# Prompt attention scores from whole fp32 operands in row tiles, in place of split operands

## The chip, the cores and the metric

The kernel runs on one core of one Trainium2 chip. The metric is the device time of one execution in microseconds. The matrix engine (TensorE) is called PE here, VectorE DVE, ScalarE ACT, GpSimd POOL and the engine that issues most DMAs SP. A matmul of PE is a pair of instructions: a weight load of the stationary operand (PEld in the profile) and the matmul itself, which streams the columns of the moving operand.

## The reference, cut to what matters

One step of a decoder layer: a combined input projection, two groups of attention heads, an output projection, and a gated MLP. The change lies in the attention over the prompt (1024 tokens, 64 channels to a head). For each of 8 heads of the dilated group, and for each of 8 heads of the sparse group, scores of a block of 128 queries against its keys are

```
s = jnp.einsum('bcnqhe,bcnkhe->bcnhqk', qc, kb) * SCALE        # dilated, one of three spans
s = jnp.einsum('bqgre,bige->bqgri', qg, kc) * SCALE            # sparse, compressed keys
s = jnp.einsum('bqgre,bqgke->bqgrk', qg, ks) * SCALE           # sparse, selected keys
s = jnp.einsum('bqgre,bkge->bqgrk', qg, kw) * SCALE            # sparse, window of 512
```

followed by a masked softmax and the product with the values. All data is fp32, and the contraction runs over the 64 channels.

## The kernel before, in words

The program has four stages, one after the other: `project`, `prepare` (compression of the sample's keys), `attend` (all attention, some 430 to 1003 us of the span) and `finish` (output projection and MLP). Only `attend` is changed.

`attend` makes 16 passes: passes 0 to 7 are the dilated heads (D passes below), 8 to 15 the sparse ones (N passes). A pass is a list of units, `ORDER_D` or `ORDER_N` (lines 1060 to 1062). A unit `d`, `l` or `w` with number j is the block of 128 queries j against its key blocks (`key_blocks`, line 1077): j + 1 blocks for `d` and `l`, at most five for `w`. A D pass has the eight `d` units, of 8, 7, 2, 1, 6, 5, 4 and 3 key blocks in this order, with one sample unit `sd` after the fourth. An N pass has eight `l` and eight `w` units, one unit `c` (compressed keys, 64 for each of eight query blocks) and three sample units (`sc`, `sl`, `sw`).

The work is written out by hand as a software pipeline. In stage s each engine does its part of unit s and of units before it: PE computes the scores of unit s (`qk`, line 1558), then turns the probabilities of unit s - 3 (`tr`, transposes through PE), then what the work plan puts there (`extra`: transposes of coming queries, keys, and sample keys), and multiplies probabilities with values for unit s - 4 (`pv`, every second unit). DVE adds the mask and takes the row minimum of unit s (`low`, line 1931), ACT takes the exponential a stage later, POOL scales the row (`norm`). [...]

PSUM has three banks for scores (`l_s`), four for everything that is transposed (`l_t`, the ring), and one for outputs. `score_banks` (line 1230) gives each unit one or two of the three banks, by width, and PE waits for DVE's mask of the unit that had them before (`S_PRIOR`, line 1561).

Before the change a score is made from split operands. ACT rounds queries and keys to a high part (fp32r), POOL subtracts to get the low part (`split`, lines 1479 and 1840), and the two parts lie side by side: queries as high and low (128 channels), keys once as high and low (`kA`) and once as low and high (`kB`). These are transposed through PE and copied out of PSUM by ACT and DVE in turn (`copy_out`, line 1761). A head's queries take 8 transposes and two copies (chunks `Q`), its keys 16 transposes and four copies (chunks `K`). The score matmuls contract over 128 rows: one against `kB`, one against `kA`, summed in PSUM, in pieces of up to 512 keys.

`work_plan` (line 1104) is the table that says in which stage each chunk is split (`split`) and turned (`turn`). Nothing in it depends on measured times.

Of the kernel before, what the change touches and what calls it, by code (L numbers as in the profile page):

```python
# [7 lines left out]
F32 = mybir.dt.float32  # L8
# [1095 lines left out]
def work_plan():  # L1104
# [5 lines left out]
    def q_at(p, s, chunks):  # L1110
        split[s].append(("Q", p))
        for n, x in enumerate(chunks):
            turn[x].append(("Q", p, n))

    def k_at(m, s, chunks, s_v):
# [16 lines left out]
    k_at(8, z - 1, (z, z + 1, z + 2, z + 3), z + 1)  # L1132
    k_at(9, z + 4, (z + 5, z + 6, z + 7, z + 8), z + 6)
    split[z + 6].append(("C", 0))
    turn[z + 8].append(("C", 0))
    for p in range(HB, PASSES):
        z = base(p)
        if p + 1 < PASSES:
            q_at(p + 1, z + 3, (z + 8, z + 12))
# [4 lines left out]
        if p in (HB + 2, HB + 3):  # L1144
            k_at(p, z + 2, (z + 5, z + 6, z + 7, z + 9), z + 4)
# [83 lines left out]

def score_banks():  # L1230
# [30 lines left out]
RING = 4  # L1261
E_SLOTS = 4
# [7 lines left out]
def attend(nc, t, o, scratch, const, b, past_out, held):  # L1270
# [7 lines left out]
    with ExitStack() as ctx:  # L1278
        sb = lambda name, shape, dt=F32: ctx.enter_context(nc.sbuf_tensor(name, shape, dt))
        sem = lambda name: ctx.enter_context(nc.semaphore(name))  # L1280
        late = sb("l_late", [P, 2 * SEQ], F32R)
        late_v = sb("l_late_v", [P, 2, TILES, E])
        ident_r = sb("l_ident_r", [P, P], F32R)
        q_split = sb("l_q_split", [P, TILES, 2 * E], F32R)
        k_split = sb("l_k_split", [P, TILES, 3 * E], F32R)
        c_split = sb("l_c_split", [NS, GA, 3 * E], F32R)
        v_held = [sb(f"l_v{k}", [P, TILES, E])[:] for k in range(3)] + [late_v[:, 0]]
        kA = [sb(f"l_kA{k}", [P, SEQ], F32R)[:] for k in range(3)] + [late[:, 0:SEQ]]
        kB = [sb(f"l_kB{k}", [P, SEQ], F32R)[:] for k in range(3)] + [late[:, SEQ:2 * SEQ]]
        qT = [sb(f"l_qT{k}", [P, SEQ], F32R) for k in range(2)]  # L1290
        kc_AB = sb("l_kc_AB", [P, GA, 2, NS], F32R)
# [35 lines left out]
        ident_made, zeroed, tails = sem("l_ident_made"), sem("l_zeroed"), sem("l_tails")  # L1327
# [1377 lines left out]
```

## Time and profile before

| | us |
|---|---|
| median of three runs | 1935.98 (1935.62 to 1936.65) |
| the profiled execution, its own time | 1935.82 |
| its span, first to last instruction | 1933.9 |
| attention, first score matmul to the last output copy | 435.66 to 1003 |
| one D pass (the third, from one large POOL row to the next) | 24.38 |
| one N pass (the second, from `w` 7 to `w` 7) | 44.89 |

The profile is one execution. A row of the timeline gives start and duration in us, engine, source line, operation, the tensors written and read, the part of the array in use (rows x columns, as 128\*64), and how many equal instructions are merged. A matmul's duration includes its way through the array, so successive matmuls overlap in the rows; the pace is read from one start to the next. An fp32 matmul of the program appears as two instructions, an fp32r one and a transpose as one. A bracket is the time that the engine stood idle before the row, and what released it.

### The profile page before, as it was taken

To read this page: it belongs to the slowest core of one execution; us is meant where nothing else is said; L and a number is where in the kernel's file an instruction comes from. 1 tells how busy PE (TensorE), PEld (TensorE's weight loads), DVE (VectorE), ACT (ScalarE), POOL (GpSimd) and SP (SyncE) were. 2 spreads that over 40 slices of the span, in tenths; PEclk is the share of its full clock that TensorE was granted. 3 is DMA by queue.
4 is the path that set the end of the run, shared out by engine and by line. 5 is a ranking of instruction groups with operands and counts; after the bars stand their busy time and mean duration, and the time that the engine had idled before them with its cause. 6 is when DMAs were issued, how large, how long until landed. Compare 5 with 4: busy or idle time off the path is not lost. (4 is left out here: it accounts for less than half of the span.)

```text
span 1933.9 us, 31434 instructions
## 1 busy us (share of the span) xinstructions
PE 1822.0 (94%) x12115; PEld 1537.8 (80%) x12115; DVE 1043.3 (54%) x2536; ACT 755.9 (39%) x1583; POOL 263.4 (14%) x344
## 2 busy tenths in 40 slices
PE   7999998989999899999868999999999999999998
PEld 6777777877777666666646889989989989989987
DVE  6577885236666666666654344444444444444345
ACT  6444442116776656655543232212213213213211
POOL 1000000003444444444420000000000000000000
PEclk9999998989999999999988999999999999999999
DMA  6333233315665322222335223123123113112202
GB/s 229 103 128 134 71 109 115 132 45 145 175 174 161 108 92 90 90 92 85 105 99 168 77 79 106 47 66 109 44 66 109 44 66 109 44 66 92 83 23 97
DMA packets 172124, 192.30 MB, mean 99 GB/s; under 512 B 55351, under 2 KB 138551, under 8 KB 169705
## 3 DMA queue, kind: packets, MB, share of 16 engines
q1 hardware_dynamic: 169634, 175.70, 29.1%
q0 software_dynamic: 2352, 14.73, 2.2%
q8 instruction: 92, 1.51, 0.3%
q14 instruction: 46, 0.37, 0.1%
HBM read 168.72 MB, written 59.81 MB: 118 GB/s over the span
## 5 line engine op out<-in xcount | busy, mean ns | idle before, releaser
L2356 PE MATMUL o_py<-f_h_hi,m_gu_hi 128*128 128x384 f32 (+1 forms) x1056 | 196.6, 328 | 0.5 <-DVE m_gu_lo L2540 0.5
L2356 PE MATMUL o_py<-f_h_hi,m_gu_lo 128*128 128x384 f32 (+1 forms) x1056 | 195.2, 327 | 0.0
L2356 PE MATMUL o_py<-f_h_lo,m_gu_hi 128*128 128x384 f32 (+1 forms) x1056 | 195.2, 327 | 0.0
L1929 DVE CUSTOM_DVE_ANT_0 l_e<-l_s,k_masks 128x1024 f32<-128x1024 f32 (+3 forms) x192 | 138.5, 721 | 101.9 <-PE l_s L1574 100.7
L2356 PEld LDWEIGHTS o_py<-f_h_hi,m_gu_hi 128*128 128x128 f32 x1056 | 176.6, 188 | 10.8 <-issue 8.1
L1874 ACT ACTIVATE l_e<-l_e,l_nmin 128x640 f32<-128x640 f32 (+11 forms) x224 | 168.9, 754 | 32.5 <-DVE l_nmin L1929 30.8
L2356 PEld LDWEIGHTS o_py<-f_h_lo,m_gu_hi 128*128 128x128 f32 x1056 | 176.8, 188 | 0.0
L2356 PEld LDWEIGHTS o_py<-f_h_hi,m_gu_lo 128*128 128x128 f32 x1056 | 176.8, 188 | 0.0
L2591 DVE SCALAR_TENSOR_TENSOR a_kv_nat<-m_ext,m_taps,a_kv_nat 128x384 f32<-128x384 f32 (+1 forms) x66 | 37.9, 574 | 170.1 <-ACT m_ext L2479 157.1
L2478 ACT ACTIVATE a_kv_nat<-o_py,m_taps 128x384 f32<-128x384 f32 (+1 forms) x33 | 21.6, 654 | 272.5 <-PE o_py L2356 272.5
L1614 PE MATMUL l_t<-k_ident,l_e 128*128 128x128 f32 x816 | 123.7, 277 | 0.2 <-DVE l_pT L1926 0.2
L2591 DVE SCALAR_TENSOR_TENSOR m_conv<-m_ext,m_taps,m_conv 128x384 f32<-128x384 f32 (+1 forms) x66 | 37.9, 574 | 158.9 <-ACT m_ext L2479 83.3
L1521 POOL TENSOR_SCALAR l_e<-l_e,l_rtot,a_gate_p 128x640 f32<-128x640 f32 (+7 forms) x128 | 100.0, 782 | 163.4 <-DVE l_rtot L1985 163.3
L1661 PE MATMUL l_o<-l_pT,l_v 128*64 128x256 f32 x784 | 102.3, 389 | 12.3 <-DVE l_acc L2081 9.4
L2579 DVE TENSOR_TENSOR f_x<-o_ph,f_x 128x512 f32<-128x512 f32 x125 | 85.2, 689 | 49.0 <-PE o_ph L2380 40.7
L1838 ACT ACTIVATE l_pT<-l_t 128x512 f32<-128x512 f32 (+2 forms) x144 | 67.0, 465 | 106.6 <-PE l_t L1614 104.9
L1573 PE MATMUL l_s<-l_kB,l_qT 128*128 128x512 f32 (+1 forms) x240 | 96.1, 401 | 13.1 <-DVE l_nmin L1929 12.4
L2478 ACT ACTIVATE m_conv<-o_py,m_taps 128x384 f32<-128x384 f32 (+1 forms) x33 | 21.6, 653 | 208.2 <-PE o_py L2356 208.2
L1614 PEld LDWEIGHTS l_t<-k_ident,l_e 128*128 128x128 f32 x816 | 92.9, 140 | 10.8 <-issue 4.4
L435 PE MATMUL p_pz<-p_whi,p_xhi 128*128 128x512 f32 (+3 forms) x360 | 85.0, 380 | 9.7 <-DVE p_xlo L465 7.9
L2380 PE MATMUL o_ph<-m_wd_lo,m_g_hi 128*128 128x512 f32 x236 | 93.5, 396 | 0.0
L2380 PE MATMUL o_ph<-m_wd_hi,m_g_hi 128*128 128x512 f32 x236 | 93.4, 396 | 0.0
(311 smaller groups left out, 3653.3 us busy)
## 6 DMA issues: line engine op xcount, KB each, us to landing
m_raw_gu<-in_w_gate SPq DMA_DIRECT2D x22, 512.0 KB, 3.9
m_raw_gu<-in_w_up SPq DMA_DIRECT2D x22, 512.0 KB, 5.2
m_raw_d<-in_w_down SPq DMA_DIRECT2D x11, 1024.0 KB, 4.8
k_first<-in_w_in SPq DMA_DIRECT2D x4, 2048.0 KB, 9.4
a_kd_k<-in_state_dil SPq DMA_DIRECT2D x8, 1024.0 KB, 8.2
a_kd_v<-in_state_dil SPq DMA_DIRECT2D x8, 1024.0 KB, 8.1
a_kd_k<-in_cache_slc SPq DMA_DIRECT2D x128, 64.0 KB, 1.8
out_dil_prompt<-p_z SPq DMA_DIRECT2D x16, 256.0 KB
```

What stands on the lines that cost most here:

```text
L435: last = nc.tensor.matmul(pz[slot][0:r, 0:wd], xs[:, slot, c, 0:r], ws[G % 2][:, c, 0:wd], start=(j == 0 and c == 0), stop=(j == 2 and c = ...
L1521: nc.gpsimd.tensor_scalar(e, e, rtot[:, k:k + 1], g, ALU.mult, ALU.mult).then_inc(normed, 1)
L1573: nc.tensor.matmul(dst, lhs, kB[slot_of(m)][:, c:c + w], start=True, stop=False)
L1614: last = nc.tensor.transpose(dst[:, x * P:(x + 1) * P], e_ring[:, k, (blk - a) * P:(blk - a + 1) * P], ident[:])
L1661: last = nc.tensor.matmul(o_ps[half, 0:2 * P], v[:, blk, :], pT[:, n % 2, x, :], start=(first and x < 2), stop=(kind != "l" and x >= len(b ...
L1838: copy = lambda dst, src: nc.scalar.activation(dst, src, ACT.Copy)
L1874: nc.scalar.activation(e, e, ACT.Exp, bias=nmin[0:r, k:k + 1], scale=-1.0, accum_out=total[0:r, k:k + 1]).then_inc(exped, 1)
L1929: return nc.vector.tensor_tensor_reduce(out=dst, in0=src, in1=m, scale=1.0, scalar=CLAMP, op0=ALU.add, op1=ALU.min, accum_out=low)
L2356: last = nc.tensor.matmul(bank[q % 2][:, 0:w], ws[k][:, m, c, :], hs[:, c, t0:t0 + w], start=(j == 0 and c == 0), stop=(j == 2 and c == KC ...
L2380: last = nc.tensor.matmul(down_bank(i, d), a[:, k, tile * P:(tile + 1) * P], w[:, k, half * HALF:(half + 1) * HALF], start=(n == 0), stop= ...
L2579: nc.vector.tensor_tensor(xs, down_bank(i, d), xs, ALU.add).then_inc(d_added, 1)
L2591: ins = nc.vector.scalar_tensor_tensor(out=cv, in0=taps_at[n], scalar=taps[:, 2 * i + k, n:n + 1], in1=cv, op0=ALU.mult, op1=ALU.add)
```

## The change

Queries and keys are no longer split. The buffers hold whole fp32 operands of 64 channels, each twice: in partitions 0 to 63 and again in 64 to 127 (`qT`, `kT`). A score is then one fp32 matmul over 64 rows of the array. A unit of more than four key blocks is cut in two (`first_half`): the first half of its blocks in rows 0 to 63, the rest in rows 64 to 127, each into its own PSUM bank, side by side around the bank border. A unit of up to four blocks takes rows 0 to 63 alone. The unit `c` alternates the two row halves over its eight matmuls and now gets two banks.

Queries are transposed straight from the loaded tensor, two blocks at a time (4 transposes to a head), and a chunk is copied out in four pieces of 64 partitions x 256; keys take 8 transposes of 64 columns in two chunks, each copied twice (64 x 512). ACT's rounding copies and POOL's subtractions of Q and K are gone, and those of the compressed keys; the values of the compressed branch are split as before. SP's loads of coming queries and keys wait for the transposes now, not for the splits.

```diff
     def k_at(m, chunks, s_v):
-        split[s].append(("K", m))
         split[s_v].append(("V", m))
...
         if p + 1 < HB:
-            k_at(p + 1, z + 1, (z + 4, z + 5, z + 6, z + 7), z + 6)
+            k_at(p + 1, (z + 4, z + 6), z + 6)
...
+def first_half(u):
+    kind, p, j = UNITS[u]
+    if kind == "c":
+        return TILES // 2 * NS
+    if kind in "dlw":
+        a, z = key_blocks(kind, j)
+        return (z - a) // 2 * P if z - a > 4 else 0
+    return 0
...
-        n = -(-width(u) // 512)
+        n = 2 if first_half(u) else -(-width(u) // 512)
...
-                    lhs = qT[p % 2][:, j * P:(j + 1) * P]
-                    for c in range(a * P, z * P, 512):
-                        w = min(512, z * P - c)
-                        dst = out[:, c - a * P:c - a * P + w]
-                        nc.tensor.matmul(dst, lhs, kB[slot_of(m)][:, c:c + w], start=True, stop=False)
-                        last = nc.tensor.matmul(dst, lhs, kA[slot_of(m)][:, c:c + w], start=False, stop=True)
-                    last.then_inc(s_filled, 1)
+                    tok, keys = slice(j * P, (j + 1) * P), kT[slot_of(m)]
+                    w0, w = first_half(u), (z - a) * P
+                    if w0:
+                        nc.tensor.matmul(out[:, 0:w0], qT[p % 2][0:E, tok], keys[0:E, a * P:a * P + w0], start=True, stop=True)
+                    hp = slice(E, 2 * E) if w0 else slice(0, E)
+                    nc.tensor.matmul(out[:, w0:w], qT[p % 2][hp, tok], keys[hp, a * P + w0:z * P], start=True, stop=True).then_inc(s_filled, 1)
                 elif kind == "c":
-                        nc.tensor.matmul(dst, lhs, kc_AB[:, g, 1, :], start=True, stop=False)
-                        last = nc.tensor.matmul(dst, lhs, kc_AB[:, g, 0, :], start=False, stop=True)
+                        k, hp = n % 2 * (TILES // 2) + n // 2, slice(n % 2 * E, (n % 2 + 1) * E)
+                        last = nc.tensor.matmul(out[:, k * NS:(k + 1) * NS], qT[p % 2][hp, k * P:(k + 1) * P], kc_T2[hp, g, :], start=True, stop=True)
...
                 if kind == "Q":
+                    for k in range(2):
+                        tiles = b.q_nat[:, p % 2, 4 * e[2] + 2 * k:4 * e[2] + 2 * k + 2, :].rearrange("p a n -> p (a n)")
+                        last = nc.tensor.transpose(dst[:, k * P:(k + 1) * P], tiles, ident[:])
                 elif kind == "K":
                     for k in range(4):
-                        last = nc.tensor.transpose(dst[:, k * P:(k + 1) * P].bitcast(F32R), k_split[:, e[2] % 2 * 4 + k, x:x + 2 * E], ident_r[:])
+                        last = nc.tensor.transpose(dst[0:E, k * P:(k + 1) * P], b.kv_nat[:, p % 2, 4 * e[2] + k, 0, :], ident[:])
...
             elif kind == "K":
-                dst, src = (kA, kB)[e[2] // 2][slot_of(p)][:, e[2] % 2 * 512:(e[2] % 2 + 1) * 512], src[:]
+                for half in range(2):
+                    ins = copy(kT[slot_of(p)][half * E:(half + 1) * E, e[2] * 512:(e[2] + 1) * 512], src[0:E, :])
...
-                if kind == "Q":
-                    need(pool, q_hi, n + 1)
-                    nc.gpsimd.tensor_tensor(q_split[:, :, E:2 * E], b.q_nat[:, n % 2], q_split[:, :, 0:E].bitcast(F32), ALU.subtract).then_inc(q_lo, 1)
```

How PE's list of instructions changes shows at three places. The first is a D pass, stages 4 to 5, between the sample unit and the unit of six key blocks; `l_t<-l_e` rows are transposes of probabilities, `q` and `k` rows the chunks Q and K.

```order
 L1614 MATMUL l_t<-k_ident,l_e 128x128 x7
-L1707 MATMUL l_t<-l_ident_r,l_q_split 128x128 x4
-L1713 MATMUL l_t<-l_ident_r,l_k_split 128x128 x4
-L1573 MATMUL l_s<-l_kB,l_qT 128x512
-L1574 MATMUL l_s<-l_kA,l_qT 128x512
-L1573 MATMUL l_s<-l_kB,l_qT 128x256
-L1574 MATMUL l_s<-l_kA,l_qT 128x256
+L1709 MATMUL l_t<-k_ident,a_q_nat 128x128 x2
+L1714 MATMUL l_t<-k_ident,a_kv_nat 64x128 x4
+L1574 MATMUL l_s<-l_kT,l_qT 128x384
+L1576 MATMUL l_s<-l_kT,l_qT 128x384
 L1614 MATMUL l_t<-k_ident,l_e 128x128 x2
```

The six-block unit goes from four matmuls to two (each of which is two instructions), and the K transposes write 64 partitions instead of 128. The second place is an N pass after the sample unit `sl`, where the units of four, three and four key blocks follow each other.

```order
 L1614 MATMUL l_t<-k_ident,l_e 128x128 x5
-L1573 MATMUL l_s<-l_kB,l_qT 128x512
-L1574 MATMUL l_s<-l_kA,l_qT 128x512
-L1614 MATMUL l_t<-k_ident,l_e 128x128 x5
-L1661 MATMUL l_o<-l_pT,l_v 64x256 x6
-L1573 MATMUL l_s<-l_kB,l_qT 128x384
-L1574 MATMUL l_s<-l_kA,l_qT 128x384
+L1576 MATMUL l_s<-l_kT,l_qT 128x512
+L1614 MATMUL l_t<-k_ident,l_e 128x128 x5
+L1662 MATMUL l_o<-l_pT,l_v 64x256 x6
+L1576 MATMUL l_s<-l_kT,l_qT 128x384
 L1614 MATMUL l_t<-k_ident,l_e 128x128 x5
```

Each of these units keeps its width and becomes one matmul of 64 rows, between the same neighbours. The third place is the unit `c` of an N pass, with the end of the seven-block unit ahead of it and the transposes of the last pass's sample unit behind it; a bracket names the semaphores that a row waits for. Before:

```order
L1573 MATMUL l_s<-l_kB,l_qT 128x384
L1574 MATMUL l_s<-l_kA,l_qT 128x384
L1614 MATMUL l_t<-k_ident,l_e 128x128 [waits l_normed]
L1614 MATMUL l_t<-k_ident,l_e 128x128 x2
L1581 MATMUL l_s<-l_kc_AB,l_qT 128x64
L1582 MATMUL l_s<-l_kc_AB,l_qT 128x64
```

Seven more such pairs follow there. Now:

```order
L1574 MATMUL l_s<-l_kT,l_qT 128x384 [waits l_masked]
L1576 MATMUL l_s<-l_kT,l_qT 128x512
L1614 MATMUL l_t<-k_ident,l_e 128x128 [waits l_normed]
L1614 MATMUL l_t<-k_ident,l_e 128x128 x2
L1582 MATMUL l_s<-l_kc_T,l_qT 128x64 [waits l_masked]
L1582 MATMUL l_s<-l_kc_T,l_qT 128x64 x7
L1634 MATMUL l_t<-k_ident,l_e 128x64 [waits l_taken_by_dve,l_normed]
```

The sixteen matmuls of `c` become eight, and the first of them now waits for a mask: in the kernel before, `c` had a score bank that neither neighbour used; now it takes the two banks of the seven-block unit, and the five-block unit behind it waits for the mask of `c`.

## Rows read from the trace of the kernel before

**Rows 1.** Windows, two passes: length; busy PE, PEld, DVE, ACT, POOL; clock; DMA.
```profile
466.05:490.43 24.38, 23.51 (x232) 17.95 (x230) 16.87 (x48) 17.32 (x40) 10.11 (x14) 1.00 0.61 171
687.03:731.92 44.89, 41.01 (x332) 30.12 (x330) 29.42 (x101) 27.32 (x65) 18.75 (x24) 1.00 0.31 95
```
**Rows 2.** Timeline of PE in that N pass: rows with a wait.
```profile
692.46 1.06 PE L1620 MATMUL l_t<-k_ident,l_e 128*64 128x128 f32 x8 [0.91 <-POOL l_e L1504]
...
703.07 0.50 PE L1573 MATMUL l_s<-l_kB,l_qT 128*128 128x512 f32 x1 [0.53 <-DVE l_nmin L1929]
...
714.74 1.52 PE L1661 MATMUL l_o<-l_pT,l_v 128*64 128x256 f32 x12 [1.10 <-DVE l_acc L2081]
```
**Rows 3.** The same timeline: scores of a five-block unit.
```profile
707.39 0.50 PE L1573 MATMUL l_s<-l_kB,l_qT 128*128 128x512 f32 x1 [0.69 <-DVE l_nmin L1929]
707.73 0.40 PE L1574 MATMUL l_s<-l_kA,l_qT 128*128 128x512 f32 x1
707.96 0.22 PE L1573 MATMUL l_s<-l_kB,l_qT 128*128 128x128 f32 x1
708.02 0.27 PE L1574 MATMUL l_s<-l_kA,l_qT 128*128 128x128 f32 x1
708.13 0.84 PE L1614 MATMUL l_t<-k_ident,l_e 128*128 128x128 f32 x6
```
**Rows 4.** The same timeline: values of two key blocks, then fp32 scores of `sl`.
```profile
709.46 0.65 PE L1661 MATMUL l_o<-l_pT,l_v 128*64 128x256 f32 x4
709.95 1.88 PE L1596 MATMUL l_s<-a_kd_T,a_bd_nsa 128*64 128x512 f32 x4
711.66 0.28 PE L1598 MATMUL l_t<-a_kn_T,a_bd_nsa 128*64 128x64 f32 x2
```
**Rows 5.** PE in the compression stage: fp32 matmuls that alternate the row halves.
```profile
414.79 6.64 PE L889 MATMUL c_hidden<-c_xT,k_w 64*128 64x126 f32 x116
```
**Rows 6.** The N pass: one score matmul ahead of two kinds of transpose.
```profile
712.71 0.39 PE L1574 MATMUL l_s<-l_kA,l_qT 128*128 128x512 f32 x1
712.93 0.71 PE L1614 MATMUL l_t<-k_ident,l_e 128*128 128x128 f32 x5
...
717.42 0.40 PE L1574 MATMUL l_s<-l_kA,l_qT 128*128 128x512 f32 x1
717.75 0.76 PE L1634 MATMUL l_t<-k_ident,l_e 64*128 64x64 f32 x9
```
**Rows 7.** Timeline of PE in a D pass: a K chunk, then sample keys.
```profile
504.52 0.54 PE L1713 MATMUL l_t<-l_ident_r,l_k_split 128*128 128x128 f32 x4
504.92 0.66 PE L1723 MATMUL l_t<-k_ident,a_kd_k 128*128 128x128 f32 x4
```
**Rows 8.** Unit `c` on PE: its first matmul, what follows it, next unit.
```profile
728.26 0.28 PE L1581 MATMUL l_s<-l_kc_AB,l_qT 128*128 128x64 f32 x1
...
730.15 0.52 PE L1634 MATMUL l_t<-k_ident,l_e 64*128 64x64 f32 x5
...
731.92 0.50 PE L1573 MATMUL l_s<-l_kB,l_qT 128*128 128x512 f32 x1
```
**Rows 9.** DVE there: mask of the seven-block unit, last step of `c`'s mask.
```profile
728.22 1.09 DVE L1929 CUSTOM_DVE_ANT_0 l_e<-l_s,k_masks 128x896 f32<-128x896 f32 x1 [0.58 <-PE l_s L1574]
...
731.70 0.17 DVE L1949 TENSOR_SCALAR l_c_min<-l_c_min 128x8 f32<-128x8 f32 x1
```
**Rows 10.** Start of attention on PE: first transposes, first scores.
```profile
431.56 1.23 PE L1707 MATMUL l_t<-l_ident_r,l_q_split 128*128 128x128 f32 x8 [3.27 <-POOL l_q_split L1482]
...
435.66 0.79 PE L1573 MATMUL l_s<-l_kB,l_qT 128*128 128x512 f32 x1 [0.69 <-ACT l_kB L1838]
```
**Rows 11.** The D pass: DVE's Q copy and what follows, a 64-partition copy.
```profile
495.04 0.68 DVE L1926 CAST l_qT<-l_t 128x512 fp32r<-128x512 f32 x1
496.87 1.02 DVE L1929 CUSTOM_DVE_ANT_0 l_e<-l_s,k_smask 128x832 f32<-128x832 f32 x1 [1.15 <-PE l_s L1589]
...
498.75 0.38 ACT L1838 ACTIVATE l_o_low<-l_o 64x256 f32<-64x256 f32 x1
```

More of the change, by code:

```diff
@@ L1108, in work_plan, with q_at, k_at @@
     split = {s: [] for s in range(-1, STAGES)}
-    def q_at(p, s, chunks):
-        split[s].append(("Q", p))
+    def q_at(p, chunks):
         for n, x in enumerate(chunks):
             turn[x].append(("Q", p, n))
-    def k_at(m, s, chunks, s_v):
-        split[s].append(("K", m))
+    def k_at(m, chunks, s_v):
         split[s_v].append(("V", m))
@@ L1280, in attend @@
         sem = lambda name: ctx.enter_context(nc.semaphore(name))
-        late = sb("l_late", [P, 2 * SEQ], F32R)
+        late = sb("l_late", [P, 2 * SEQ])
         late_v = sb("l_late_v", [P, 2, TILES, E])
[L1283 to L1286, printed above, removed]
         v_held = [sb(f"l_v{k}", [P, TILES, E])[:] for k in range(3)] + [late_v[:, 0]]
[L1288 to L1291, printed above, removed]
+        kT = [sb(f"l_kT{k}", [P, SEQ])[:] for k in range(3)] + [late[:, 0:SEQ]]
+        qT = [sb(f"l_qT{k}", [P, SEQ]) for k in range(2)]
+        kc_T2 = sb("l_kc_T2", [P, GA, NS])
         vc_split = sb("l_vc_split", [P, GA, 2 * E], F32R)
@@ L1360, in attend @@
         Q_CHUNKS = lambda p: [("Q", p, n) for n in range(2)]
-        K_CHUNKS = lambda m: [("K", m, n) for n in range(4)]
+        K_CHUNKS = lambda m: [("K", m, n) for n in range(2)]
         def last_job(m):
@@ L1371, in attend @@
         BEFORE = {m: max([x for x in range(m) if slot_of(x) == slot_of(m)], default=None) for m in range(12)}
-        order_q = [e[1] for s in range(-1, STAGES) for e in split_at[s] if e[0] == "Q"]
-        order_k = [e[1] for s in range(-1, STAGES) for e in split_at[s] if e[0] == "K"]
+        order_q = [e[1] for s in range(-1, STAGES) for e in turn_at[s] if e[0] == "Q" and e[2] == 1]
+        order_k = [e[1] for s in range(-1, STAGES) for e in turn_at[s] if e[0] == "K" and e[2] == 1]
         order_v = [e[1] for s in range(-1, STAGES) for e in split_at[s] if e[0] == "V"]
@@ L1655, in pv @@
                         c = UNIT["c", p, 0]
+                        need(pe, c_lo, (p - HB) // RA + 1)
                         emptied(pe, ("tr", c, 0), ("tr", c, 1))
@@ L1745, in extra @@
                 last.then_inc(t_filled, 1)
-            need(pe, ident_made, 1)
             for s in stages():
@@ L1769, in copy_out @@
                     done(eng, s_filled, last_q(p - 2))
-                dst, src = qT[p % 2][:, e[2] * 512:(e[2] + 1) * 512], src[:]
+                dst = qT[p % 2][:, e[2] * 512:(e[2] + 1) * 512].rearrange("p (a x n) -> p a x n", x=2, n=P)
+                for x in range(2):
+                    for half in range(2):
+                        ins = copy(dst[half * E:(half + 1) * E, :, x, :], src[x * E:(x + 1) * E, 0:2 * P].rearrange("p (a n) -> p a n", n=P))
+                ins.then_inc(taken[OUT[e][0]], 1)
+                return
             elif kind == "K":
@@ L1775, in copy_out @@
                     filled(eng, "pv", UNIT["sd", HB - 1, 0])
-                dst, src = (kA, kB)[e[2] // 2][slot_of(p)][:, e[2] % 2 * 512:(e[2] % 2 + 1) * 512], src[:]
+                for half in range(2):
+                    ins = copy(kT[slot_of(p)][half * E:(half + 1) * E, e[2] * 512:(e[2] + 1) * 512], src[0:E, :])
+                ins.then_inc(taken[OUT[e][0]], 1)
+                return
             elif kind == "C":
-                dst, src = kc_AB[:, p].rearrange("p a n -> p (a n)"), src[:, 0:2 * NS]
+                for half in range(2):
+                    ins = copy(kc_T2[half * E:(half + 1) * E, p], src[0:E, 0:NS])
+                ins.then_inc(taken[OUT[e][0]], 1)
+                return
             elif kind == "kd":
```

81 lines of the change are left out of this document (31 added, 50 removed).

## The prediction

> **What bounds the kernel now.** I read the windows first, then PE's timeline inside one D and one N pass, then the rows of the operations that the change swaps. In the D pass PE is busy for 23.51 of 24.38 us and DVE, ACT and POOL for 16.87, 17.32 and 10.11 [rows 1]: PE sets the time, and what PE gets more or less of is paid or gained nearly in full. In the N pass PE is busy for 41.01 of 44.89 us; the 3.88 us left are waits, of which the reader finds 0.91, 0.53, 0.69 and 1.10 us ahead of rows that wait for POOL, DVE and DVE's output sum [rows 2, 3]. The clock is at 1.00 in both passes, the upper level of 2.4 GHz. So the question is how much work PE gains or loses, and how much of it falls into the waits of the N passes. ACT and POOL are not the bound, so the splits taken from them are worth nothing by themselves.
>
> **Price of a score.** Before, a 512-column fp32r matmul takes 0.23 us from start to start (707.73 to 707.96) and a 128-column one 0.06, with 0.11 to the first transpose [rows 3]. That is 0.45 ns a column, twice for the two matmuls, so n blocks of 128 keys cost 0.17, 0.23, 0.35, 0.46 us for n = 1 to 4 and 0.63, 0.69, 0.81, 0.92 for 5 to 8. After, a matmul of whole fp32 is two instructions (streams below), and each takes 512 columns in (711.66 - 709.95) / 4 = 0.43 us [rows 4], 0.835 ns a column: 0.21, 0.43, 0.64, 0.855 us for n = 1 to 4 in one row tile. For more blocks I take the two row tiles as running side by side: in the compression stage 116 instructions of 64 rows start within 6.64 - 0.27 us, 0.055 each or 0.11 a pair, and one of 126 columns alone would take 0.105 [rows 5]. That a lone pair of matmuls does this too shows in four instructions of 256 columns in two column tiles, done in 709.95 - 709.46 = 0.49 us, two times 0.214 and not three [rows 4]. The wider tile then sets the time: 3, 3, 4, 4 blocks for n = 5 to 8, that is 0.64, 0.64, 0.855, 0.855.
>
> The difference for n = 1 to 8 is +0.04, +0.20, +0.29, +0.395, +0.01, -0.05, +0.045, -0.065. The eight units of a D pass, and the `l` units of an N pass, gain 0.865 us; the `w` units (1 to 4 blocks, and four times five) 0.925 + 4 x 0.01 = 0.965. Two tiles at once only bring back what whole fp32 costs more; the units in one tile pay it.
>
> **Price of another shape of the array.** The same 512-column matmul reaches its successor after 0.22 us when that has the same shape and after 0.33 when it uses 64 rows [rows 6]: a change of shape costs 0.10 us. A score matmul that follows a wait or a change also pays for its weights, 0.34 against 0.23 us [rows 3], 0.11 more. Scores now use 64 rows while the transposes before and after use 128. Leaving a score costs 0.10 for all 8 units of a D pass (0.80). Entering costs 0.21 where transposes stand ahead; behind values PE changed shape before as well. That is 4 units of a D pass (0.84). A K chunk has its own shape too (64 columns): three changes more in a pass, 0.30. In an N pass 7 entries beside `c` (1.47), and 14 exits more with one less, where the transposes of `sl` with 64 rows follow (1.30).
>
> **What goes.** A K chunk of four fp32r transposes took 504.92 - 504.52 = 0.40 us, 0.10 each [rows 7]. Sixteen become eight fp32 ones into 64 partitions, and those of that shape take (1.06 - 0.27) / 7 = 0.11 [rows 2]: 1.60 - 0.90 = 0.70 less for each K load. Q goes from eight to four of 0.11: 0.36 less. ACT's and POOL's splits go at no gain, since the Q copies, four of 64 x 256 for one of 128 x 512, cost DVE some 4 x 0.4 for 0.68 in a D pass [rows 11], and that fits into the 1.15 us for which DVE then waits for PE; ACT has room too. SP's loads come some stages later and still a pass early.
>
> The Trainium skill (TensorEngine Tiling (Array Packing), Restrictions and Gotchas) says that column tiling excludes the transpose mode for fp32 input, which speaks against the K transposes, as they now write 64 columns. Here the trace differs: the eight transposes of 128\*64 in [rows 2] are eight instructions of 0.11 us, and a plain fp32 matmul would be sixteen of 0.107. By the rule each K transpose would take 0.21 us.
>
> **A D pass.** 0.865 + 0.84 + 0.80 + 0.30 - 0.70 - 0.36 = +1.75 us; eight of them +14.0, less 0.4 for the ninth K load among them: +13.6.
>
> **An N pass.** Scores 0.865 + 0.965, shapes 1.47 + 1.30, Q -0.36: +4.24. The unit `c` took 730.15 - 728.26 = 1.89 us [rows 8]. Now it first waits for the mask of the seven-block unit, which ends at 728.22 + 1.09 = 729.31 [rows 9]; PE would go on at 729.37 and needs 0.11 for weights and eight pairs of 0.11 [rows 5], the change of shape to the 64-row transposes behind it being gone: 730.36, or +0.2. The next unit waits for the mask of `c`, which ended at 731.87 [rows 9] and now ends some 0.3 later, while PE comes there 0.2 after 731.92 [rows 8]: +0.1, in all +0.3. Of the waits, 1.10 us ahead of the values hides what the four-block unit in front of it gains (0.395 + 0.21 + 0.10 = 0.70); that wait hangs on DVE, which starts from `sl`, ahead of that unit. The 0.91 us hides two exits, the 0.53 one: 0.30. The 0.69 has an exit more and a Q chunk less ahead of it: nothing. So +4.24 + 0.3 - 1.0 = +3.5 us; eight of them +28.3, with two K loads -0.8: +27.5.
>
> **The start.** The first transposes waited 3.27 us for POOL's split, and the first score came at 435.66, 4.1 us after the first transpose at 431.56 [rows 10]. Now the transposes start some 2 us sooner, and DVE's copies (four of 0.4, two of 0.68) take some 3 us behind them: -2.3 us, between -1 and -3.5.
>
> The sum is 13.6 + 27.5 - 2.3 = +39 us. The profiled execution took 1935.82 us, which is the median of the three runs (1935.98) within 0.2, so 1975.
>
> **Bounds.** The trace has no lone 64-row stream. Its price lies between that of an fp32r one (0.45 ns a column) and that of fp32 with its own weight load unhidden (0.835, and 0.11 us a stream); I take 0.835, as [rows 4, 5] agree on it for 128 and for 64 rows. The shape change lies between 0 and 0.21 each way; I take the row. The waits of the N passes hide between 0 and 3.88 us a pass; I take 1.0, as only those with a longer unit ahead can. Half the changes free is -18 us; as much again hidden in waits -8; a new microsecond of wait a pass behind the longer scores +16.
>
> **Rivals.** (a) Changes of shape cost nothing when only the rows change, since weights for other rows load meanwhile. For it: pairs in [rows 5] start without loss. Against it: [rows 6] is just a change of rows. D: 0.865 - 1.06 = -0.2; N: 1.83 - 0.36 + 0.2 - 0.4 = +1.3; with the start 1942. (b) Two row tiles do not overlap for a lone pair, whose four streams run one after the other: +2.6 us for `d` and `l`, +1.7 for `w`, 16 x 2.6 + 8 x 1.7 = +55 on top, 2030. Against it: [rows 4]. (c) Faster: a stream that uses half the rows runs near the fp32r pace, 0.42 ns a column. Then scores cost 2.56 against 4.25 us in `d` and `l`, the D pass loses 0.8 us and the N pass about 1.1, and with the start it gives 1918. The scores after cost 8 x (2 x 5.12 + 4.69) = 119 us in all, so this decides from 0.67 of the price, 0.56 ns a column, down. Against it: 126 columns a tile take 0.11 us with both tiles at work [rows 5]; only if that is one port shared by two tiles could a tile alone be quicker. (d) The K transposes run as full matmuls: 12 loads x 8 x 0.10 = +10, 1985. This is what the rule of the Trainium skill quoted above would do.
>
> **Chances.** The forecast, slower by 15 to 65 us: 78 in 100. (a) 7, (b) 5, (c) 5, (d) 5. The range 1948 to 2004 takes in (d) and the bounds above, singly and mostly in pairs. About 0.2% is what a measurement of this kernel can tell from no change, 4 us: faster has (c), 5 in 100; within it lies a part of (a), 4; slower has the rest.
>
> **What would show it.** Attention should end near 1042 us instead of 1003, and `finish` should last as long as before. A D pass should take about 26.1 us, an N pass about 48.4. Units of four blocks should stand about 0.86 us on PE, those of eight 0.86 with two tiles starting together; the row behind a score should come 0.10 us later than its columns need. PE should wait about 1 us ahead of `c`, and the wait of 1.10 ahead of the values should shrink to 0.4. Four-block scores of 0.46 us would prove the pace wrong, four streams in a row for eight blocks the overlap, and a D pass under 24.4 us the whole.

## The result, and the profile after

The changed kernel took 1965.1 us, median of four runs (1963.66 to 1965.52), against 1935.8 (1935.39 to 1936.65) for the kernel before: a ratio of 1.0145, 95% interval 1.0132 to 1.0157. It is slower, as forecast; 1975 was predicted, 1948 to 2004 the range. The profiled execution took 1964.94 us with a span of 1963.1, 29.2 more than before. From one mask of an eight-block prompt unit to the next (DVE's 128x1024 row that reads `k_masks`, once in a pass; the last mask is that of the last prompt unit) the traces give:

| us | before | after | difference | predicted |
|---|---|---|---|---|
| start of the span to the first mask | 437.78 | 436.96 | -0.8 | -2.3 |
| eight D passes | 196.58 | 210.81 | +14.2 | +13.6 |
| N passes, to the last mask | 360.24 | 380.24 | +20.0 | +27.5 |
| last mask to the first matmul of `finish` | 24.71 | 22.48 | -2.2 | 0 |
| `finish` | 914.63 | 912.62 | -2.0 | 0 |

The windows of the two passes that stand in [rows 1], now of the changed kernel: length; busy PE, PEld, DVE, ACT, POOL; clock; DMA.

```profile
465.78:492.14 26.36, 25.21 (x218) 15.45 (x216) 17.41 (x49) 17.30 (x40) 7.67 (x12) 1.00 0.56 161
702.60:750.60 48.00, 44.25 (x326) 26.10 (x326) 29.85 (x100) 27.89 (x68) 17.59 (x23) 1.00 0.30 89
```

PE is still the bound, with 25.21 of 26.36 and 44.25 of 48.00 us, and POOL lost work to no effect. ACT lost none: its copies in pieces took the place of the splits. That N pass in the timeline of PE, the answer to [rows 2, 3, 6, 8]: rows with waits, scores of a four-block unit (729.23), of the eight-block unit (742.80) and of `c` (747.78).

```profile
708.01 1.06 PE L1620 MATMUL l_t<-k_ident,l_e 128*64 128x128 f32 x8 [0.64 <-POOL l_e L1506]
...
719.52 0.48 PE L1574 MATMUL l_s<-l_kT,l_qT 64*128 64x256 f32 x1 [0.44 <-DVE l_nmin L1925]
...
723.92 0.48 PE L1574 MATMUL l_s<-l_kT,l_qT 64*128 64x256 f32 x1 [0.56 <-DVE l_nmin L1925]
...
724.77 0.87 PE L1614 MATMUL l_t<-k_ident,l_e 128*128 128x128 f32 x6
...
729.23 1.12 PE L1576 MATMUL l_s<-l_kT,l_qT 64*128 64x512 f32 x2
730.29 0.76 PE L1614 MATMUL l_t<-k_ident,l_e 128*128 128x128 f32 x5
731.71 1.52 PE L1662 MATMUL l_o<-l_pT,l_v 128*64 128x256 f32 x12 [0.66 <-DVE l_acc L2077]
...
742.80 0.69 PE L1574 MATMUL l_s<-l_kT,l_qT 64*128 64x512 f32 x1 [0.37 <-DVE l_nmin L1925]
742.81 0.69 PE L1576 MATMUL l_s<-l_kT,l_qT 64*128 64x512 f32 x1
...
743.86 0.66 PE L1614 MATMUL l_t<-k_ident,l_e 128*128 128x128 f32 x4
...
747.78 1.11 PE L1582 MATMUL l_s<-l_kc_T,l_qT 64*128 64x64 f32 x16 [0.71 <-DVE l_nmin L1925]
```

The four-block unit takes 1.06 us to the next row. Before it took 0.54, from the following row to the transposes at 712.93 in [rows 6]:

```profile
712.39 0.48 PE L1573 MATMUL l_s<-l_kB,l_qT 128*128 128x512 f32 x1
```

The eight-block unit now takes the same 1.06 us: its two row tiles start 0.01 us apart and run through side by side. The four waits of [rows 2, 3], 3.23 us together, are 0.64, 0.44, 0.56 and 0.66 now, 2.30.

A D pass has a wait that it did not have. The stage behind the sample unit, all engines, in the changed kernel:

```profile
525.33 0.60 PE L1714 MATMUL l_t<-k_ident,a_kv_nat 128*64 128x128 f32 x4
...
525.53 1.55 ACT L1848 ACTIVATE l_qT<-l_t 64x256 f32<-64x256 f32 x4
...
525.97 1.38 DVE L1922 COPY l_kT<-l_t 64x512 f32<-64x512 f32 x2
...
527.10 0.38 ACT L1848 ACTIVATE l_o_low<-l_o 64x256 f32<-64x256 f32 x1
...
527.52 0.42 DVE L2077 TENSOR_TENSOR l_acc<-l_o,l_o_low 64x256 f32<-64x256 f32 x1 [0.17 <-ACT l_o_low L1848]
...
528.08 0.44 PE L1662 MATMUL l_o<-l_pT,l_v 128*64 128x256 f32 x2 [0.94 <-DVE l_acc L2077]
```

And in the kernel before:

```profile
498.14 0.59 ACT L1838 ACTIVATE l_qT<-l_t 128x512 fp32r<-128x512 f32 x1
...
498.48 0.68 DVE L1926 CAST l_kA<-l_t 128x512 fp32r<-128x512 f32 x1
...
499.19 0.42 DVE L2081 TENSOR_TENSOR l_acc<-l_o,l_o_low 64x256 f32<-64x256 f32 x1
...
499.76 0.62 PE L1661 MATMUL l_o<-l_pT,l_v 128*64 128x256 f32 x3
```

DVE's key copies take 1.38 us for 0.68, ACT's query copies 1.55 for 0.59, and the output sum `l_acc`, for which PE's next value matmul waits, stands behind both: 0.94 us of idle PE.

### The profile page after: what moved, and what is told of

Same layout as the page of the kernel before. It is cut to its first block and busy times, and to the rows that moved or that the text cites. A ratio compares the mean times of both kernels' runs of the same rounds, so it can differ in the third digit from the quotient of the medians.

```text
span 1963.1 us, 31127 instructions
## 1 busy us (share of the span) xinstructions
PE 1857.4 (95%) x11953; PEld 1480.0 (75%) x11953; DVE 1057.3 (54%) x2564; ACT 758.8 (39%) x1608; POOL 229.3 (12%) x314
## 5 line engine op out<-in xcount | busy, mean ns | idle before, releaser
L1614 PEld LDWEIGHTS l_t<-k_ident,l_e 128*128 128x128 f32 x816 | 86.9, 140 | 90.4 <-issue 47.8
L1576 PE MATMUL l_s<-l_kT,l_qT 64*128 64x384 f32 (+3 forms) x320 | 145.1, 533 | 0.0
L1614 PE MATMUL l_t<-k_ident,l_e 128*128 128x128 f32 x816 | 131.1, 286 | 0.0
```

The costliest lines, as they stand in the source:

```text
L1576: nc.tensor.matmul(out[:, w0:w], qT[p % 2][hp, tok], keys[hp, a * P + w0:z * P], start=True, stop=True).then_inc(s_filled, 1)
L1614: last = nc.tensor.transpose(dst[:, x * P:(x + 1) * P], e_ring[:, k, (blk - a) * P:(blk - a + 1) * P], ident[:])
```

## The experiments

All edits are made to the changed kernel, unless the text ahead of an edit names another; a ratio is to the kernel before, timed on the same chip. For the steady passes I take the sum of the medians of each unit's interval, mask to mask (D passes 1 to 6, N passes 12 to 15). The D passes before run from 23.80 to 25.02 us; their mean is 24.30.

| us | D pass | N pass |
|---|---|---|
| before | 24.05 | 44.95 |
| changed | 26.39 | 47.75 |
| small units in 128 rows | 25.71 | 46.73 |
| halves from two blocks, 3 banks | 25.56 | 46.72 |
| the same, 4 banks and ring of 3 | 27.03 | 45.02 |
| serial halves, 64 rows | 28.23 | 51.13 |
| serial halves, 128 rows | 27.26 | 49.65 |
| key transposes in pairs | 26.29 | 47.75 |
| chunks of Q and K in later stages | 25.62 | 47.76 |
| combined, last version | 25.16 | 44.59 |

**What a change of shape costs.**

```diff
-                    hp = slice(E, 2 * E) if w0 else slice(0, E)
+                    hp = slice(E, 2 * E) if w0 else slice(0, 2 * E)
```

> The changed kernel with one edit: the units of one to four key blocks use all 128 rows of the array instead of rows 0 to 63 (both copies of query and key, so their scores come out doubled; the columns streamed, the banks and everything else stay). Theory (a change of shape costs 0.10 us on leaving a score and 0.21 on entering it from transposes, weights included): in a D pass four exits and two entries go, 4 x 0.10 + 2 x 0.21 = 0.82 us; in an N pass five exits and three entries (the unit `l` 3 stands ahead of a wait and counts nothing), 1.13 us. 8 x 0.82 + 8 x 1.13 = -15.6, so about 1949 against 1965 of the changed kernel. Rival (the shape costs nothing, the longer streams are all of the loss): 1965. A second rival, that only what lies off the waits counts in half the places: 1957.

1951.57 us, ratio 1.0085 (1.0069 to 1.0101). The steady passes gain 0.68 us (0.82 expected) and 1.02 (1.13). The same columns are streamed; here is the one-block unit `l` 0 between transposes, first in the changed kernel:

```profile
858.32 0.76 PE L1614 MATMUL l_t<-k_ident,l_e 128*128 128x128 f32 x5
859.02 0.49 PE L1576 MATMUL l_s<-l_kT,l_qT 64*128 64x128 f32 x2
859.43 0.77 PE L1614 MATMUL l_t<-k_ident,l_e 128*128 128x128 f32 x5
```

then in 128 rows:

```profile
854.59 0.71 PE L1614 MATMUL l_t<-k_ident,l_e 128*128 128x128 f32 x5
855.14 0.39 PE L1576 MATMUL l_s<-l_kT,l_qT 128*128 128x128 f32 x2
855.36 0.71 PE L1614 MATMUL l_t<-k_ident,l_e 128*128 128x128 f32 x5
```

From transposes to transposes 1.11 against 0.77 us: 0.34 for entering and leaving, where 0.31 had been counted. Rival (a), changes of rows that cost nothing, falls.

**What the second row tile is worth.**

```diff
-                    hp = slice(E, 2 * E) if w0 else slice(0, E)
+                    hp = slice(0, E)
```

> The changed kernel with one edit: the second half of a unit of more than four key blocks uses rows 0 to 63 like the first, so the two halves of a unit run one after the other. Theory (the two row tiles of a pair run fully side by side): 5, 6, 7, 8 blocks grow by 2, 3, 3, 4 blocks of 0.214 us, 2.57 us in a set of d or l units and 1.71 in one of w units, 8 x (2 x 2.57 + 1.71) = +55 us, some of it in waits: 2013 to 2020. Rival (the tiles share one port and overlap little, the pair was never worth much): under 1985.

2033.46 us, ratio 1.0507 (1.0486 to 1.0528): the pair runs side by side, and rival (b) falls. It is 68 us more than the changed kernel, where the theory had up to 55. The steady passes grew by 1.84 and 3.38 us (of 2.57 and 4.28 of streams; what is short of that filled waits), 42 in all. Four passes grew by some 24 more, and in these the clock is low: at the start of attention it stays at 1.2 GHz until 453.4 us (439.5 in the changed kernel), and in three N passes it falls to that again, for 10 to 17 us. One of these falls, in windows (columns as above):

```profile
676.00:680.00 4.00, 3.40 (x18) 2.10 (x20) 2.78 (x8) 1.14 (x3) 2.09 (x2) 0.83 0.18 55
680.00:684.00 4.00, 4.00 (x13) 1.98 (x10) 1.84 (x6) 0.90 (x3) 1.04 (x1) 0.50 0.00 0
```

0.50 is 1.2 GHz. Ahead of it PE had waited 1.25 us at 676.60; the changed kernel has the same wait there, 1.24, and stays at 1.00. Why it fell here is open. The next kernel changes nothing but the rows:

```diff
-                        nc.tensor.matmul(out[:, 0:w0], qT[p % 2][0:E, tok], keys[0:E, a * P:a * P + w0], start=True, stop=True)
-                    hp = slice(0, E)
+                        nc.tensor.matmul(out[:, 0:w0], qT[p % 2][:, tok], keys[:, a * P:a * P + w0], start=True, stop=True)
+                    hp = slice(0, 2 * E)
```

> The kernel with serial halves, with one more edit: all score matmuls of prompt units use the 128 rows (scores come out doubled), so that no prompt score changes the array's shape; the columns streamed are those of the serial kernel (2033 us, of which the falls of the clock inside attention, four stretches of 9 to 16 us at 1.2 GHz that the changed kernel does not have, make some 20). Theory (each change of shape costs 0.10 us and 0.21 with its weights, for big units as for small): the small units' edit alone gave 10 us of 15.6; here all 24 x 8 units have it, so -20 to -25 of steady passes: a D pass 28.2 to about 26.8, an N pass 51.1 to 49.6, and 2008 if the clock falls as before, 1990 if the falls were tied to half the rows being idle. Rival (only lone small units pay): D 27.5, N 50.4, that is -10.

1991.25 us, ratio 1.0289 (1.0268 to 1.031). No fall of the clock inside attention is in its trace, and the mean granted clock of all four executions says the same, 0.985 to 0.988 against 0.973 to 0.975 with half rows. So here the falls went with the half rows, as the 1990 of the expectation supposed; why is not shown. Serial halves are not needed for a fall: the kernel with the masks' own buffer, further down, has one of 3.4 us at 743.6. The passes lose 0.97 and 1.48 us, 0.29 and 0.46 more than the small units alone had given, where four exits and two entries of big units in a D pass would make 0.82. In the windows of one D and one N pass PE is busy 1.70 and 2.49 us less than in the serial kernel (26.08 for 27.78, 45.97 for 48.46), about the 1.64 and 2.77 that all shapes were counted at, but it idles more: the missing part fell into waits.

**What a lone stream costs, and the banks.**

```diff
-        return (z - a) // 2 * P if z - a > 4 else 0
+        return (z - a) // 2 * P if z - a > 1 else 0
```

> The changed kernel with one edit: units of two, three and four key blocks are cut in two row tiles as well, in two of the three score banks. Theory (a lone tile pays full streams, and two tiles run side by side): their streams fall from 2, 3, 4 blocks to 1, 2, 2, that is 4 x 0.214 = 0.86 us in each set of units, 24 sets, -20.5 us. Against it, each of these units now takes two of three banks and waits for the mask of the unit just before, as `c` does for 0.71 us: with eighteen units of an N pass and six of a D pass so placed and 0.1 to 0.5 us each, +10 to +40. Theory with small waits 1950, with the waits of `c` everywhere 1985. Rival (the lone streams are not what costs): no fall of the score matmuls on the matrix engine at all, only waits, over 1975.

1953.03 us, ratio 1.009 (1.0072 to 1.0108). The two-block unit `l` 1 as two tiles:

```profile
852.73 0.37 PE L1574 MATMUL l_s<-l_kT,l_qT 64*128 64x128 f32 x1
852.74 0.37 PE L1576 MATMUL l_s<-l_kT,l_qT 64*128 64x128 f32 x1
...
853.15 0.77 PE L1614 MATMUL l_t<-k_ident,l_e 128*128 128x128 f32 x5
```

It takes 0.42 us. In the changed kernel one tile took 0.62, from this row to the transposes at 858.32 above:

```profile
857.70 0.70 PE L1576 MATMUL l_s<-l_kT,l_qT 64*128 64x256 f32 x2
```

A D pass keeps 0.83 of the 0.86 us, an N pass 1.03 of 1.72; there PE is busy 1.65 us less (42.62 for 44.27 in the windows of one pass), and the rest went into waits. The Trainium skill (TensorEngine Tiling (Array Packing), Restrictions and Gotchas) says that different row tiles write to different PSUM banks; each unit here so takes two, and no run put two tiles into one. With the same cut and a fourth bank, taken from the ring:

```diff
-RING = 4
-S_BANKS = 3
+RING = 3
+S_BANKS = 4
```

> The changed kernel with units of two to four key blocks cut in two row tiles, and with four score banks and a ring of three for transposes in place of three and four. With three score banks that cut gave back 11 us of 20. Theory (the other half went to waits for the masks, since neighbours shared a bank): with two pairs of banks these waits go, and 1944 to 1948 results, unless the shorter ring costs the same. Rival (the ring decides: four turns in flight are needed, copies are late with three): over 1955. A second rival (the rest of the gain was lost to waits elsewhere, not to banks): 1953 as with three banks.

1950.88 us, ratio 1.0078 (1.0056 to 1.0099). Both were right, each in its place: the N pass falls by 1.70 us more, to the length of before, and the D pass rises by 1.47. There PE now waits for copies out of the ring, which with a ring of four it does not, as in this pass:

```profile
545.96 0.66 PE L1723 MATMUL l_t<-k_ident,a_kd_k 128*128 128x128 f32 x4 [1.32 <-DVE l_pT L1922]
...
557.59 0.60 PE L1714 MATMUL l_t<-k_ident,a_kv_nat 128*64 128x128 f32 x4 [0.78 <-DVE l_pT L1922]
```

Such waits take some 1.6 us of an N pass too, less than the waits for masks that went.

**The new wait of the D passes.**

```diff
-    if e[0] == "Q" and e[1] > HB:
+    if e[0] == "Q" and e[1] > 0:
```

> The changed kernel with one edit: the first half of a head's queries (four pieces of 64 x 256) is copied out by ACT instead of DVE in the D passes too. Theory (the wait of 0.94 us ahead of the values in each D pass, which the kernel before does not have, is DVE's, held up by its four copies of 0.42 us in place of one of 0.68): the wait goes and seven passes gain up to 0.94 us, -4 to -6.6: 1959 to 1961. Rival (that wait comes from the order of DVE's list, whoever copies, or ACT's four copies of 0.38 hold up its exponentials by as much): 1965 or more.

1964.87 us, ratio 1.0148 (1.0126 to 1.0169); the wait is 0.93. The theory of this run is wrong, and its rival holds: DVE's query copies had been hidden in its wait for the sample scores, as predicted.

```diff
-                    for k in range(4):
-                        last = nc.tensor.transpose(dst[0:E, k * P:(k + 1) * P], b.kv_nat[:, p % 2, 4 * e[2] + k, 0, :], ident[:])
+                    for k in range(2):
+                        tiles = b.kv_nat[:, p % 2, 0, 4 * e[2] + 2 * k:4 * e[2] + 2 * k + 2, :].rearrange("p a n -> p (a n)")
+                        last = nc.tensor.transpose(dst[:, k * P:(k + 1) * P], tiles, ident[:])
```

> The changed kernel with one edit: keys are transposed two blocks at a time, as queries are (keys and values loaded into separate halves of the buffer), so a chunk is two transposes of 128 x 128 in place of four of 64 columns, and a chunk is copied out in four pieces of 64 x 256 in place of two of 64 x 512. Counted on the matrix engine alone: 4 x 0.109 us and three changes of shape of 0.10 less to a load, 12 x 0.74 = -8.9, about 1955. Theory (the wait of 0.94 us in each D pass hangs on DVE, whose copy of the first key chunk, 1.38 us, stands ahead of its output sum): the pieces take DVE 4 x 0.42 = 1.68, 0.3 more, and what the first chunk saves on the matrix engine falls into that wait, so a D pass gains only the second chunk less 0.3, about nothing: 1962 to 1966.

1965.15 us, ratio 1.0152 (1.0132 to 1.0172): a D pass gains 0.10. PE is busy 0.44 us less in it (24.89 for 25.33), not 0.74: the four transposes less are there, the three changes of shape cost nothing (more on this below). The wait grew from 0.94 to 1.29 us. What PE saves ahead of that wait is lost in it, and DVE's pieces add to it. Then, in the changed kernel again, the chunks were moved, first the keys:

```diff
-            k_at(p + 1, (z + 4, z + 6), z + 6)
+            k_at(p + 1, (z + 5, z + 7), z + 6)
```

> The changed kernel with one line of the work plan: a head's key chunks in the D passes are turned one stage later each (fifth and seventh stage of the pass instead of fourth and sixth). Theory (the wait of 0.94 us is DVE's output sum behind the two copies of the first key chunk, 1.38 us for 0.68 before): in the fifth and seventh stage DVE has no output sum to make, the wait goes, and seven passes gain 0.94 us: -6.6, 1958. Rival (the sum was late since ACT's half of it was, or any copy in these stages is late for something): 1964 or more.

1966.66 us, ratio 1.0158 (1.0139 to 1.0176). The same stage:

```profile
527.85 1.55 ACT L1848 ACTIVATE l_qT<-l_t 64x256 f32<-64x256 f32 x4
...
529.42 0.38 ACT L1848 ACTIVATE l_o_low<-l_o 64x256 f32<-64x256 f32 x1
...
529.84 0.42 DVE L2077 TENSOR_TENSOR l_acc<-l_o,l_o_low 64x256 f32<-64x256 f32 x1 [1.52 <-ACT l_o_low L1848]
...
530.40 0.44 PE L1662 MATMUL l_o<-l_pT,l_v 128*64 128x256 f32 x2 [0.84 <-DVE l_acc L2077]
```

DVE now idles for 1.52 us, and the sum waits for ACT's half, behind ACT's query pieces. Two causes had ended together, and the rival of this run holds. So both move:

```diff
-        q_at(p + 1, (z + 3, z + 4))
+        q_at(p + 1, (z + 3, z + 5))
```

> The changed kernel with two lines of the work plan: in the D passes the key chunks are turned in the fifth and seventh stage (instead of the fourth and sixth), as before, and the second query chunk in the fifth as well (instead of the fourth). With the keys alone moved, the wait ahead of the values stayed at 0.84 us, now behind ACT's half of the output sum, which stood behind ACT's four query pieces (1.55 us). Theory (either set of copies in pieces, DVE's keys or ACT's queries, holds the output sum up by itself, and the two end together): with both out of that stage the wait goes, seven passes gain 0.9 us, 1957 to 1960. Rival (the wait moves to the next stage that has copies): 1964 or more.

1965.52 us, ratio 1.0149 (1.0127 to 1.0172), and still the D passes gain 0.77 us each, for 0.9 in the theory. The gain is lost at one place, the border to the N passes:

```profile
639.29 1.57 SPq L1426 DMA_DIRECT2D k_masks<-in_masks  x1
...
644.79 1.23 DVE L1925 CUSTOM_DVE_ANT_0 l_e<-l_s,k_masks 128x1024 f32<-128x1024 f32 x1 [2.44 <-DMA k_masks<-in_masks]
...
646.08 1.00 PE L1574 MATMUL l_s<-l_kT,l_qT 64*128 64x384 f32 x1 [3.06 <-DVE l_nmin L1925]
```

The sparse masks are loaded into the dilated ones' buffer once the last dilated unit is masked, and land over 5 us later. PE waits 3.06 us, and in the window behind the granted clock is 0.57 on the mean, at 1.2 GHz for most of it:

```profile
644.80:648.20 3.40, 2.12 (x5) 0.62 (x6) 2.18 (x7) 1.24 (x2) 0.59 (x1) 0.57 0.20 59
```

So the masks got a buffer of their own, on top of the two moves:

```diff
-                    if s == UNIT["d", HB - 1, j] + 1:
-                        done(sp, masked, s - 1)
-                        sp.dma_start(masks[:, cols], t["masks"][:, M_SLC + cols.start:M_SLC + cols.stop]).then_inc(mask_in, 16)
+                    if s == base(2) + (j == 2):
+                        sp.dma_start(l_masks[:, cols], t["masks"][:, M_SLC + cols.start:M_SLC + cols.stop]).then_inc(mask_in, 16)
```

> The kernel with the query and key chunks in the later stages, with one more edit: the masks of the first sparse units get a buffer of their own, loaded in the third D pass, instead of the dilated masks' buffer, which is free only after the last dilated unit is masked. In the kernel before this edit the D passes had gained 0.77 us each and the whole nothing: the last D pass and the first N pass took 3.9 us more, where the matrix engine waits 3.06 us for DVE, DVE for the masks' transfer, and the granted clock falls to 1.2 GHz behind it. Theory (the gain of the D passes was given back there, by a transfer that takes its own time however early the engines arrive): the interval behind the last dilated mask falls from 6.4 to about 4 us, the next ones by some 3, 1958 to 1961. Rival (what holds the first N pass are the keys loaded last, not the masks): 1964 to 1966.

1958.86 us, ratio 1.0117 (1.0096 to 1.0137), as the theory had it. The interval behind the last dilated mask is 3.97 us for 6.38, the first N pass 48.19 for 51.98, and PE waits 0.65:

```profile
641.69 1.22 DVE L1924 CUSTOM_DVE_ANT_0 l_e<-l_s,l_masks 128x1024 f32<-128x1024 f32 x1
...
642.98 0.59 PE L1573 MATMUL l_s<-l_kT,l_qT 64*128 64x384 f32 x1 [0.65 <-DVE l_nmin L1924]
```

**Together.** The cut from four blocks, 128 rows for smaller units, the later stages, and four banks in the N passes alone:

```diff
-        return (z - a) // 2 * P if z - a > 4 else 0
+        return (z - a) // 2 * P if z - a > 3 else 0
...
+                nc.gpsimd.memset(qT[k][:, 0:3 * P], 0.0).then_inc(q_zero, 1)
...
+        banks = 4 if u > base(HB) else 3
```

> What the runs point to, together, on the changed kernel: units of four key blocks cut in two row tiles like the larger ones; units of one to three blocks in 128 rows, with the rows 64 to 127 of their queries held at zero (so the scores are whole, and the copies of these rows are left out); the query and key chunks of the D passes in the later stages; and a fourth score bank, taken from the ring, in the N passes alone. Theory by the passes measured: a D pass 25.56 with the cut, less 0.15, 0.16 and 0.03 for the shapes of three, one and two blocks, less 0.9 for the wait, 24.3 against 24.05 before the change; an N pass 45.02 with four banks, less some 0.4 for shapes, 44.6 against 44.95. That makes 8 x (2.1 + 3.1) = 42 us less than the changed kernel: 1923, and 1930 if the wait of the D passes stays; 1936 before the change. Rival (what one edit gives back the next one's waits take, since DVE's masks and copies set the pace once scores are shorter): 1940 to 1950.

1939.99 us, ratio 1.002 (1.0009 to 1.003): short of 1923, and the rival holds. A D pass is 25.16 for 24.3: PE idles 0.8 us of it, 0.6 of that ahead of scores that wait for DVE's masks. An N pass is 45.40 for 44.6: units of two and three blocks in 128 rows lost there, as it is 0.38 more than with both cut in two tiles. And the border to the N passes was still in it. With the masks' own buffer, and in the N passes the cut from two blocks:

```diff
-        return (z - a) // 2 * P if z - a > 3 else 0
+        return (z - a) // 2 * P if z - a > (3 if p < HB else 1) else 0
```

> The combined kernel, with two more edits: the sparse masks in a buffer of their own, and in the N passes the units of two and three key blocks cut in two row tiles as well, one block alone staying in 128 rows. Theory: the transition to the N passes gives 3 to 6 us, an N pass goes from 45.4 to about 45.0 as in the kernel with four banks (-3), a D pass stays at 25.16: 1940 - 8 = 1932, against 1935 to 1936 before the change, so level with it or just ahead. Rival (the transition is not the masks'): 1937.

1931.64 us, ratio 0.9974 (0.9964 to 0.9984), as expected: faster than both kernels, by 0.26% than the one before. Its two passes in windows:

```profile
510.43:535.63 25.20, 24.41 (x220) 15.48 (x220) 16.87 (x50) 17.27 (x41) 7.67 (x11) 1.00 0.59 169
820.63:865.40 44.77, 42.74 (x339) 25.70 (x340) 29.63 (x100) 27.41 (x70) 17.53 (x24) 1.00 0.32 95
```

From the first mask to the last it is not shorter than before (557.8 against 556.8 us in the profiled executions): the eight D passes still lose 4.2 us in sum, and the N passes gain 3.2. It is ahead by what precedes and follows, of which the part that follows was not explained (see `finish` below). PE still waits 1.6 us of an N pass for copies out of the ring of three.

## Why the prediction was right, and where it was not

The sign, the bound and the mechanism were right; of the sum of +39, 29.2 came. The term that was mis-sized is the number of shape changes.

- **Scores.** Right. The lone stream costs 0.835 ns a column in each of its two instructions (512 columns: 729.23 to 730.29 is two of 0.43, an entry's weights and an exit), and pairs overlap. What was named as proof of the contrary, four-block scores of 0.46 or four streams in a row, did not come. Rivals (b) and (c) are out.
- **Shapes.** A change of rows was priced right, 0.34 us measured for 0.31 to enter and leave, but counted too often. This is the step that failed: "In an N pass 7 entries beside `c` (1.47)". Three of the seven, `l` 4, `w` 4 and `l` 7, stand behind a wait (719.52, 723.92 and 742.80 above). There the first weights had been paid before too: `w` 4 takes 0.85 us (723.92 to 724.77) for 0.74 in [rows 3], just the exit more. That is 3 x 0.21 = 0.63 us a pass too much; 3.54 - 0.63 = 2.9, and the undisturbed N passes grew by 2.75 to 2.81, the one shown by 3.14. Over eight passes it is 5.0 of the 7.5 us by which that term was too large. Most of the rest is in three passes: the first, at the border (+1.7, not explained), and the two with key loads (+2.0 each, next point).
- **Shapes of the key chunks.** Wrong: "three changes more in a pass, 0.30" cost nothing. Here rows stay at 128 and only the columns change, from 64 to 128 between the two rows of the changed kernel:

```profile
530.97 0.60 PE L1714 MATMUL l_t<-k_ident,a_kv_nat 128*64 128x128 f32 x4
531.41 0.60 PE L1723 MATMUL l_t<-k_ident,a_kd_k 128*128 128x128 f32 x4
```

From start to start it is 0.44 us, four of 0.11 and nothing more, and the run with key transposes in pairs saved 0.44 us of PE where 0.74 was counted. So a key load saves 0.70 us, not 0.40: that makes 2.2 us of growth in the two N passes with loads, where 2.0 was measured, and a D pass counted 0.30 too long.
- **Waits.** 0.93 us of the four waits went, for 1.0. The sum is right by luck, as the single shares were off: 0.44 of the 1.10, for 0.70, and 0.13 of the 0.69, for nothing.
- **The unit `c`.** Right: from the unit ahead of it to the one behind, 4.83 us became 5.15, +0.32 for +0.3, with a wait of 0.71 for about 1.
- **The D pass.** +1.98 in the pass of [rows 1], +2.09 in the mean of the six steady ones, for +1.75: near by luck, as errors offset. The entry of the seven-block unit stood behind a wait of 0.30 us, which went, so 0.51 too much was counted, beside the 0.30 of the key chunks. The row before:

```profile
488.04 0.50 PE L1573 MATMUL l_s<-l_kB,l_qT 128*128 128x512 f32 x1 [0.30 <-DVE l_nmin L1929]
```

And the copies were weighed only where they fit: for the query copies on DVE "that fits" (its 1.15 us of waiting are 0.27 now), but the key copies, 0.7 us longer ahead of the output sum, were not priced, nor ACT's query pieces, for which the text said "ACT has room too". These made the wait of 0.94: 1.75 - 0.51 - 0.30 + 0.94 = 1.88. The runs on the chunks' stages showed it, both causes at once. The sum of the eight, +14.2 for +13.6, hides two more differences: the first pass shrank by 0.6, and the last, at the border, grew by 2.3.
- **Key transposes.** Four in 0.60 us (525.33), 0.11 each, with 64 columns; rival (d) is out, and the rule of the Trainium skill quoted for it (TensorEngine Tiling (Array Packing), Restrictions and Gotchas) is not borne out here.
- **The start.** The wait of 3.27 us [rows 10] is 0.97:

```profile
428.25 0.68 PE L898 MATMUL c_small<-c_q_new,k_w 128*64 128x126 f32 x2 [4.51 <-DVE c_q_new L1056]
...
430.76 1.09 PE L1709 MATMUL l_t<-k_ident,a_q_nat 128*128 128x128 f32 x4 [0.97 <-PEq L773]
...
434.83 1.22 PE L1574 MATMUL l_s<-l_kT,l_qT 64*128 64x512 f32 x1 [1.28 <-ACT l_kT L1848]
```

Before, the row that stands at 428.25 here, in the last burst of `prepare`, came at 426.76:

```profile
426.76 0.68 PE L898 MATMUL c_small<-c_q_new,k_w 128*64 128x126 f32 x2 [4.51 <-DVE c_q_new L1056]
```

From that row to the first mask it is 8.7 us for 11.0: -2.3, as forecast. `prepare` itself, whose code is the same, ended 1.5 us later.
- **`finish`.** "As long as before" was wrong by 4.2 us. Before, its first matmul waited 16.47 us, and the next were at 1.2 GHz until 1025; after, the wait is 14.09 us and the full clock comes 3.4 us after the first matmul instead of 5.8. The first matmul before:

```profile
1019.30 0.79 PE L2300 MATMUL o_py<-o_w_hi,o_o_hi 128*128 128x512 f32 x1 [16.47 <-DVE o_o_lo L2520]
```

And after:

```profile
1050.50 0.79 PE L2296 MATMUL o_py<-o_w_hi,o_o_hi 128*128 128x512 f32 x1 [14.09 <-DVE o_o_lo L2516]
```

The wait hangs on the output's rows coming back from memory (`o_rows<-scratch_oTp`): from the first issue to the last row of ACT that waits for it 8.9 us before (1008.01 to 1016.93) and 6.5 after (1041.59 to 1048.13). In the profiles of the experiments the stretch from the last mask lies between 22.2 and 23.7 us. Whether it is the change or the execution was not tried.

## What to carry to other kernels

Count the price of entering another array shape only where PE comes with work behind work; behind a wait it added nothing here, and what a unit saves ahead of a wait is lost in it. Price a change of rows and a change of columns apart. When a copy is cut into pieces, go down the list of every engine that copies to the next result that the bound engine waits for: two lists can end together, and then mending one shows nothing. A gain of equal stages can stop at a border where a transfer takes its own time, so look there before calling the mechanism wrong.

## What the runs showed of the hardware that was not expected

Going from fp32 transposes into 128 columns to such into 64 and back costs nothing (0.11 us from start to start throughout), while a small unit of 64 rows between transposes of 128 rows costs 0.34 us to enter and leave. Two matmuls of fp32 in the two row halves start 0.01 us apart and cost what the longer one costs; that was forecast, and it holds down to 128 columns. The granted clock fell to 1.2 GHz in the middle of attention, for 10 to 17 us at a time, in the kernel whose big units ran serially in half of the rows; ahead of the fall shown PE had waited 1.25 us, as in the changed kernel, which kept the full clock. With 128 rows and the same columns it did not fall. Why is open.
